# Mixture head of a two-layer encoder: router on un-normalised x, token-major h in single precision, first halves during the last projection

## The chip, the cores and the metric

The kernel runs on one core of one Trainium2 chip. The time is that of the whole program on the device, in microseconds. Of the engines, TensorE (PE, with its weight loads PEld) multiplies, VectorE (DVE) and ScalarE (ACT) work element by element, SyncE (SP) issues the loads of the weights, and GpSimd (POOL) a few small ones.

## The reference

One sequence of 256 tokens, width 1024, all in float32, goes through two layers. Layer 0 ends in a dense SwiGLU, layer 1 in a mixture of eight SwiGLU experts of width 3584, two per token. The part that matters here is the end of layer 1:

```python
x = x + merged @ w_o[layer]
hf = rmsnorm(x, ffn_norm_g[layer])     # x * rsqrt(mean(x*x) + EPS) * g, per token
logits = hf @ w_router + b_router
top_val, top_idx = lax.top_k(logits, 2)
top_w = softmax(top_val)
gate = sum(one_hot(top_idx, 8) * top_w[..., None], axis=-2)
for e in range(8):
    out = out + gate[..., e:e + 1] * ((silu(hf @ w1[e]) * (hf @ w3[e])) @ w2[e])
x = x + out
```

## The kernel before, in words

**Precision.** A product of float32 operands is made as three reduced-precision products (fp32r): each operand is split into a high half and the rest, and `mm3` adds hi x hi, hi x lo, lo x hi. Weights arrive in chunks of 1 MB in six slots of `raw` (SyncE, `expert_loads`), are split in pieces of 128 x 1024 by ScalarE (high half, `whi`) and VectorE (low half, `wlo`), and lie in four slots, so that a piece can be split once the piece four before it is used. Three pieces (`LEAD - 1`) are split ahead of the block in work.

**Order.** The trunk follows one list of steps (`steps(l)`), written out by hand; each engine walks the same list and does its part of each step. `half0`, `quart1` and so on are parts of a projection block, `evac` takes its result out of PSUM. Activations are stored with channels on the partitions and the 256 tokens in the columns. The blocks of a layer start with the conv gate `g` and the conv input `a`, made from x times the gain and scaled afterwards by the token's root; then `bkv` (keys and values), from the normalised h (`merged`, halves `hhi` and `hlo`). `spread` puts the tokens' roots into all partitions by four rows of single-precision matmuls, `rb` copies them out, `norm` makes h. The layer ends in the blocks `wo0` and `wo1`, which are added to x.

**The head of the mixture** (between `wo1` and the experts). Squares and their sums over channels (`square`, `sumsq`), the roots and their spread, h; 16 transposes of h to token-major form; the router's matmuls; the split of token-major h into three bf16 parts (`part`, lines 750, 1185, 754, 1191); on VectorE the two largest logits of each token, the mask and, after five small matmuls (position of each token in its expert's list), `posm`; a selection matrix for the first expert; the transposes of x for the residual. `keep_warm` matmuls fill TensorE's pauses.

**An expert's round** (`Fori(0, E)`, lines 1616 to 1680 on TensorE). At most 128 tokens of the expert are gathered: `gather` multiplies token-major h by the selection matrix, with all bf16 parts, 8 channel tiles x 2 token tiles x 3 parts. The result is split again (lines 772, 773, 861). Then 84 pieces of weights: blocks of `w1`, `w3`, `w2`, 512 hidden columns each, seven of each kind. `turn_up` transposes the hidden tile, `scatter` adds the previous expert's rows back. The gather for the next expert stands in TensorE's order between the last `turn_up` and the last `w2` block:

```python
if (w, j) == ("w2", EJ - 1):
    turn_up(b, e, EJ - 1)
    gather(b, e, 2)
```

At a round's end ScalarE and VectorE take out the down projection, scaled by the gate (lines 817 and 1302), after three splits for the next round (inside a conditional, absent in the last round).

## Time and profile before

| | |
|---|---|
| median of 3 runs | 1744.57 us (1740.95 to 1745.63) |
| the profiled execution | 1738.46 us, its span 1736.7 us |
| TensorE busy | 1709.3 us, 98% |
| VectorE, ScalarE busy | 1445.3 us (83%), 1226.0 us (71%) |
| moved by DMA | 470.58 MB, mean 271 GB/s |

Times in rows are microseconds from the start of the span unless marked ns. A matmul's duration is from its start to its modelled end, longer than the distance to the next matmul's start, which is what a stream of them costs. A single-precision (f32 on both sides, not split) matmul appears as two rows, a transpose as one.

### The profile page before, as it was taken

To read this page: it belongs to the slowest core of one execution; us is meant where nothing else is said; L and a number is where in the kernel's file an instruction comes from. 1 tells how busy PE (TensorE), PEld (TensorE's weight loads), DVE (VectorE), ACT (ScalarE), POOL (GpSimd) and SP (SyncE) were. 2 spreads that over 40 slices of the span, in tenths; PEclk is the share of its full clock that TensorE was granted. 3 is DMA by queue.
4 is the path that set the end of the run, shared out by engine and by line. 5 is a ranking of instruction groups with operands and counts; after the bars stand their busy time and mean duration, and the time that the engine had idled before them with its cause. 6 is when DMAs were issued, how large, how long until landed. Compare 5 with 4: busy or idle time off the path is not lost.

```text
span 1736.7 us, 29123 instructions
## 1 busy us (share of the span) xinstructions
PE 1709.3 (98%) x10584; PEld 1509.9 (87%) x10584; DVE 1445.3 (83%) x1742; ACT 1226.0 (71%) x1537; POOL 47.1 (3%) x71
## 2 busy tenths in 40 slices
PE   9999999999999999999999999999999999999997
PEld 9989999999998999888888888888888788788886
DVE  6898776555689887699899899899898998898996
ACT  5587665444567765578878878778787887878784
POOL 1120000000013000000000000000000000000000
PEclk9999999999999999999999999999999999999998
DMA  9545454555545445299999999999999999999993
GB/s 307 185 154 171 156 188 168 179 195 175 166 155 149 146 152 172 95 342 373 338 348 387 325 350 379 336 361 361 333 361 371 328 367 348 340 371 341 349 376 140
DMA packets 206381, 470.58 MB, mean 271 GB/s; under 512 B 8048, under 2 KB 12448, under 8 KB 206304
## 3 DMA queue, kind: packets, MB, share of 16 engines
q1 hardware_dynamic: 203504, 462.89, 75.5%
q0 software_dynamic: 2688, 6.54, 1.7%
q8 instruction: 53, 0.87, 0.2%
q14 instruction: 24, 0.20, 0.0%
q10 hardware_dynamic: 112, 0.08, 0.0%
HBM read 468.42 MB, written 1.06 MB: 270 GB/s over the span
## 4 chain that ended last, share of the span: by engine, by line
PE 91%; DVE 4%; ACT 2%; issue 2%; ACTq 0%; DVEq 0%
PE bank L1338 28%; PE bank L1340 27%; PE bank L1339 27%; DVE wlo L844 1%; PE bank L1628 1%; PE bank L1616 1%; PE bank L1480 1%; PE bank L1511 1%; ACT whi L741 1%; PE bank L1496 1%; PE bank L1449 1%; PE bank L1571 1%; PE bank L1654 1%; PE bank L1655 0%; PE bank L1433 0%
## 5 line engine op out<-in xcount | busy, mean ns | idle before, releaser
L844 DVE TENSOR_TENSOR wlo<-raw,whi 128x1024 fp32r<-128x1024 f32 x878 | 1035.9, 1220 | 193.2 <-ACT whi L528 118.7
L741 ACT ACTIVATE whi<-raw 128x1024 fp32r<-128x1024 f32 x672 | 695.7, 1061 | 131.0 <-PE bank L1340 130.9
L1338 PE MATMUL bank<-whi,act 128*128 128x512 f32 x1344 | 531.0, 395 | 9.5 <-DVE wlo L844 7.7
L1340 PE MATMUL bank<-whi,act 128*128 128x512 f32 x1344 | 523.9, 390 | 0.0
L1339 PE MATMUL bank<-wlo,act 128*128 128x512 f32 x1344 | 523.7, 390 | 0.0
L1338 PEld LDWEIGHTS bank<-whi,act 128*128 128x128 f32 x1344 | 252.4, 188 | 67.3 <-DVE wlo L844 15.4
L1340 PEld LDWEIGHTS bank<-whi,act 128*128 128x128 f32 x1344 | 252.3, 188 | 53.4
L1339 PEld LDWEIGHTS bank<-wlo,act 128*128 128x128 f32 x1344 | 252.6, 188 | 50.1
L528 ACT ACTIVATE whi<-raw 128x1024 fp32r<-128x1024 f32 x206 | 213.1, 1055 | 92.6 <-PE bank L1340 90.7
L1338 PE MATMUL bank<-hhi,whi 128*128 128x256 f32 x896 | 257.6, 287 | 0.0
L1339 PE MATMUL bank<-hlo,whi 128*128 128x256 f32 x896 | 253.4, 283 | 0.0
L1340 PE MATMUL bank<-hhi,wlo 128*128 128x256 f32 x896 | 253.3, 283 | 0.0
L1338 PE MATMUL bank<-act,whi 128*128 128x256 f32 x672 | 191.8, 285 | 0.2
L1339 PE MATMUL bank<-act,whi 128*128 128x256 f32 x672 | 190.1, 283 | 0.0
L1340 PE MATMUL bank<-act,wlo 128*128 128x256 f32 x672 | 190.1, 283 | 0.0
L1338 PEld LDWEIGHTS bank<-hhi,whi 128*128 128x128 f32 x896 | 171.6, 192 | 8.6 <-issue 7.9
L1339 PEld LDWEIGHTS bank<-hlo,whi 128*128 128x128 f32 x896 | 171.7, 192 | 0.0
L1340 PEld LDWEIGHTS bank<-hhi,wlo 128*128 128x128 f32 x896 | 171.6, 192 | 0.0
L1338 PEld LDWEIGHTS bank<-act,whi 128*128 128x128 f32 x672 | 128.9, 192 | 3.0 <-issue 2.1
L1339 PEld LDWEIGHTS bank<-act,whi 128*128 128x128 f32 x672 | 128.9, 192 | 0.1
L1340 PEld LDWEIGHTS bank<-act,wlo 128*128 128x128 f32 x672 | 128.9, 192 | 0.0
L930 DVE SCALAR_TENSOR_TENSOR conv<-vpad,par,conv 128x256 f32<-128x256 f32 x240 | 108.5, 501 | 0.0
(194 smaller groups left out, 1302.6 us busy)
## 6 DMA issues: line engine op xcount, KB each, us to landing
raw<-in_moe_w SPq DMA_DIRECT2D x336, 1024.0 KB, 7.2
raw<-in_w_in SPq DMA_DIRECT2D x50, 1024.0 KB, 5.2
raw<-in_ffn_w SPq DMA_DIRECT2D x33, 1024.0 KB, 5.1
raw<-in_w_o SPq DMA_DIRECT2D x8, 1024.0 KB, 5.2
raw<-in_wb_w_out SPq DMA_DIRECT2D x4, 1024.0 KB, 5.2
raw<-in_na_w_out SPq DMA_DIRECT2D x4, 1024.0 KB, 5.1
raw<-in_conv_w_out SPq DMA_DIRECT2D x4, 1024.0 KB, 5.2
bias<-bias_scratch POOLq DMA_DIRECT2D x16, 192.0 KB, 3.5
```

What stands on the lines that cost most here:

```text
L528: sc.activation(whi[:, slot * PIECE:(slot + 1) * PIECE], raw[:, r:r + PIECE], ACT.Copy).then_inc(hi_ready, 1)
L741: sc.activation(whi[:, s * PIECE:(s + 1) * PIECE], raw[:, r:r + PIECE], ACT.Copy).then_inc(hi_ready, 1)
L844: dv.tensor_tensor(wlo[:, w], raw[:, r:r + PIECE], whi[:, w].bitcast(F32), ALU.subtract).then_inc(lo_ready, 1)
L930: ins = dv.scalar_tensor_tensor(tile(conv, mt), v, w, tile(conv, mt), ALU.mult, ALU.add)
L1338: pe.matmul(out, ahi, bhi, start=first, stop=False, skip_group_check=True)
L1339: pe.matmul(out, ahi, blo, start=False, stop=False, skip_group_check=True)
L1340: return pe.matmul(out, alo, bhi, start=False, stop=last, skip_group_check=True)
L1449: ins = pe.matmul(auxbank(key)[:, o:o + 2], sq[:, i * S + t * P:i * S + (t + 1) * P], blk64[:, ::HD], start=True, stop=True, skip_group_ch ...
L1480: ins = pe.matmul(auxbank(k)[:, t * S:(t + 1) * S], qk[off:off + 64, q * S + t * P:q * S + (t + 1) * P], qk[off:off + 64, kk * S:(kk + 1) ...
L1496: ins = pe.transpose(b[:, kb * S + t * P:kb * S + (t + 1) * P], big[:, o:o + P], ident)
L1511: ins = pe.matmul(auxbank(k)[off:off + 64, 0:S], v, pT[:, (h % 2) * 512 + kb * S:(h % 2) * 512 + (kb + 1) * S], start=kb == 0, stop=kb == ...
L1571: pe.matmul(bank[7][:, 0:P], vpad[:, 0:P], vpad[:, P:2 * P], start=True, stop=True)
```

## The change

- The head: token-major copies are made of x, not of h. The router multiplies x by router weights into which the norm's gain is folded (`prepare_router`), and the logits are scaled by the token's root afterwards. Sums of squares come from ScalarE's accumulator in token-major form (`first_tokens`); one row of the gain is loaded to all partitions. Token-major h is written once, in float32, and the gather multiplies it in single precision. The same copies serve as residual.
- Transposes, router matmuls, copies and squares of the first four channel tiles, the clears and three expert weight splits move between the quarters of `wo1` (steps `token0` and `ahead`).
- A SiLU of one column runs ahead of the expert loop. The gather's result is signalled and split in two halves.
- In both layers' first norm: `spread`, `rb` and the scaling of `g` come before the first quarter of `a`, the norm behind that quarter, and the sigmoid's further scaling after the norm; `bkv` waits for h two channel tiles at a time.

```diff
...
-              + do("quart0", "a") + do("spread", "rms1") + do("rb", "rms1") + do("quart1", "a") + do("evac", "g")
-              + (do("tables", "t5") if l == 0 else []) + do("norm", "rms1") + do("quart2", "a") + do("quart3", "a")
-              + do("evac", "a"))
+              + do("spread", "rms1") + do("rb", "rms1") + do("scaled", "g") + do("quart0", "a") + do("norm", "rms1")
+              + do("quart1", "a") + do("evac", "g") + (do("tables", "t5") if l == 0 else []) + do("quart2", "a")
+              + do("quart3", "a") + do("evac", "a"))
...
-        last = (do("square0", "rms2") + blk("wo1", *do("sumsq0", "rms2"))
-                + do("square1", "rms2") + do("warm", 6) + do("sumsq1", "rms2") + norm("rms2"))
+        last = (do("quart0", "wo1") + do("quart1", "wo1") + do("token0", "rms2") + do("quart2", "wo1") + do("quart3", "wo1")
+                + do("ahead", "w1") + do("evac", "wo1"))
...
+            def first_tokens():
+                sc.activation(stat[:, 92:93], stat[:, 92:93], ACT.Sqrt)
+                sc.wait_ge(xtok_half, 1)
+                for t in range(2):
+                    sc.activation(gates[:, t * D:t * D + 512], bank[t][:], ACT.Copy)
+                    ins = sc.activation(conv[:, t * 512:(t + 1) * 512], bank[t][:], ACT.Square, accum_out=sumsq[:, t:t + 1])
+                ins.then_inc(token_squares, 1)
...
-            for t in range(2):
-                for i in range(2):
-                    w = slice(t * D + i * 512, t * D + (i + 1) * 512)
-                    ins = sc.activation(part[0][:, w], bank[2 * t + i][:], ACT.Copy)
-                ins.then_inc(part_ready[0], 1)
...
+            sc.wait_ge(xtok_done, 1)
+            sc.activation(sq[:, 0:512], bank[6][:], ACT.Square, accum_out=sumsq[:, 2:3]).then_inc(token_squares, 1)
+            sc.wait_ge(xtok_copied, 1)
+            sc.activation(sq[:, 512:1024], bank[7][:], ACT.Square, accum_out=sumsq[:, 3:4]).then_inc(token_squares, 1)
+            sc.wait_ge(square_sum, 1)
+            sc.activation(rms_tok, rms_tok, ACT.Sqrt, scale=1.0 / D, bias=eps).then_inc(token_root, 1)
...
+            sc.wait_ge(e_top, 1)
+            sc.activation(stat[:, 92:93], stat[:, 42:43], ACT.Silu)
...
-                    act_evac.wait(dv, (l, "g"))
-                    v = gates[:, 0:PIECE].rearrange("p (m t) -> p m t", t=S)
-                    own(dv.tensor_tensor(v, v, rb.unsqueeze(1).broadcast_to([P, 4, S]), ALU.mult))
...
+                if name == "g":
+                    act_evac.wait(dv, key)
+                    v = gates[:, 0:PIECE].rearrange("p (m t) -> p m t", t=S)
+                    own(dv.tensor_tensor(v, v, rms_of[l, "rms1"].unsqueeze(1).broadcast_to([P, 4, S]), ALU.mult))
...
+            def prepare_router():
+                dv.wait_ge(moe_con, 32)
+                fold_gain = pcol("ffn_g", KT, KT).unsqueeze(2).broadcast_to([P, KT, E])
+                dv.tensor_tensor(wr_gain.rearrange("p (k e) -> p k e", k=KT), wr.rearrange("p (k e) -> p k e", k=KT), fold_gain,
+                                 ALU.mult).then_inc(router_ready, 1)
+                dv.memset(act[:, 6400:6656].bitcast(F32), 0.0)
+                clear_y(0)
+                dv.memset(posm, 0.0)
+                own(dv.memset(gate, 0.0))
...
-                    for dst in (act[:, 6144 + t * P:6144 + (t + 1) * P], select16[:, t * P:(t + 1) * P]):
-                        ins = dv.tensor_scalar(dst, iota[:, b * P:(b + 1) * P],
-                                               posm[:, 16 * t + x:16 * t + 16][:, bass.ds(e, 1)], None, ALU.is_equal)
+                    ins = dv.tensor_scalar(act[:, 6144 + t * P:6144 + (t + 1) * P], iota[:, b * P:(b + 1) * P],
+                                           posm[:, 16 * t + x:16 * t + 16][:, bass.ds(e, 1)], None, ALU.is_equal)
...
-            def part_rest(t):
-                dv.wait_ge(part_ready[0], t + 1)
-                for i in range(2):
-                    w = slice(t * D + i * 512, t * D + (i + 1) * 512)
-                    ins = dv.tensor_tensor(big[:, w], bank[2 * t + i][:], part[0][:, w], ALU.subtract)
-                ins.then_inc(rest_ready, 1)
-            def part_last(t):
-                w = slice(t * D, (t + 1) * D)
-                dv.wait_ge(part_ready[1], t + 1)
-                dv.tensor_tensor(part[2][:, w], big[:, w], part[1][:, w], ALU.subtract).then_inc(part_ready[2], 1)
+            def normalised_tokens(half):
+                for t in range(2):
+                    w = slice(t * D + half * 512, t * D + (half + 1) * 512)
+                    ins = dv.scalar_tensor_tensor(big[:, w], gates[:, w], rms_tok[:, t:t + 1], gain_row[:, half * 512:(half + 1) * 512],
+                                                  ALU.mult, ALU.mult)
+                ins.then_inc(htok_ready, 1)
...
-            for q in range(LEAD - 1):
-                expert_split(0, 0, q)
-            part_rest(0)
-            part_rest(1)
+            dv.wait_ge(xtok_done, 1)
+            dv.tensor_copy(gates[:, D + 512:2 * D], bank[7][:]).then_inc(xtok_copied, 1)
+            dv.wait_ge(token_squares, 2)
+            dv.tensor_copy(gates[:, 512:D], bank[6][:]).then_inc(xtok_ready, 1)
+            dv.wait_ge(token_squares, 3)
+            dv.tensor_tensor(rms_tok, sumsq[:, 0:2], sumsq[:, 2:4], ALU.add).then_inc(square_sum, 1)
+            dv.wait_ge(token_root, 1)
+            own(dv.reciprocal(rms_tok, rms_tok))
...
-                ins = dv.tensor_tensor(lg[:, tokhalf(t, E)], bank[6][:, tokhalf(t, E)], pcol("b_r", 0, E), ALU.add)
+                ins = dv.scalar_tensor_tensor(lg[:, tokhalf(t, E)], bank[4][:, tokhalf(t, E)], rms_tok[:, t:t + 1], pcol("b_r", 0, E),
+                                              ALU.mult, ALU.add)
...
-            part_last(0)
-            part_last(1)
+            dv.wait_ge(gain_loaded, 16)
+            dv.wait_ge(xtok_ready, 1)
+            normalised_tokens(0)
...
             select(0, 0, 0)
+            normalised_tokens(1)
+            own(dv.tensor_reduce(stat[:, 94:95], bank[5][:, 16:24], AX.X, ALU.max))
+            dv.tensor_copy(stat[:, 95:96].bitcast(I32), stat[:, 94:95]).then_inc(flag_ready, 1)
...
-                    if name == "bkv":
-                        h_lo.wait(pe, (l, "rms1", (k + PIECE // ncol - 1) // 2))
...
+                        if name == "bkv" and k % 2 == 0:
+                            h_lo.wait(pe, (l, "rms1", k // 2))
...
+            def tokens(ks, out):
+                for k in ks:
+                    for t in range(2):
+                        ins = pe.transpose(out[t][:, (k % 4) * P:(k % 4 + 1) * P], xT[:, k * S + t * P:k * S + (t + 1) * P], ident)
+                return ins
+            def router(ks):
+                for k in ks:
+                    for t in range(2):
+                        ins = pe.matmul(bank[4][:, t * E:(t + 1) * E], xT[:, k * S + t * P:k * S + (t + 1) * P],
+                                        wr_gain[:, k * E:(k + 1) * E], start=k == 0 and t == 0, stop=k == KT - 1,
+                                        skip_group_check=True)
+                return ins
...
+                    elif kind == "token0":
+                        pe.wait_ge(router_ready, 1)
+                        for i in range(2):
+                            x_ready.wait(pe, (1, "rms2", i))
+                        tokens(range(4), bank[0:2]).then_inc(xtok_half, 1)
+                        router(range(4))
...
+            for i in (2, 3):
+                x_ready.wait(pe, (1, "rms2", i))
+                ins = tokens((2 * i, 2 * i + 1), bank[6:8])
             ins.then_inc(xtok_done, 1)
-            keep_warm(10, bank[7])
+            router(range(4, KT)).then_inc(logits_done, 1)
+            keep_warm(12, bank[0])
...
-                        for i in range(3):
-                            ins = pe.matmul(out, part[i][:, t * D + k * P:t * D + (k + 1) * P], select16[:, t * P:(t + 1) * P],
-                                            start=(t, i, k % 4) == (0, 0, 0), stop=(t, i) == (1, 2), skip_group_check=True)
-                ins.then_inc(m["gather_done"], 1)
+                        ins = pe.matmul(out, big[:, t * D + k * P:t * D + (k + 1) * P], sel[t].bitcast(F32),
+                                        start=(t, k % 4) == (0, 0), stop=t == 1, skip_group_check=True)
+                    if k % 4 == 3:
+                        ins.then_inc(m["gather_done"], 1)
...
+                    keep_warm(5, bank[0])
                     pe.wait_ge(flag_ready, 1)
-                    for k in range(KT):
-                        ins = pe.transpose(bank[6 + k // 4][:, (k % 4) * P:(k % 4 + 1) * P], xT[:, k * S + P:(k + 1) * S], ident)
-                    ins.then_inc(xtok_done, 1)
-                pe.wait_ge(xtok_ready, 2)
...
+                                    if (w, j) == ("w1", 0) and k % 4 == 0:
+                                        pe.wait_ge(m["elo"], at(2, 1 + k // 4, b, e, GATHERS))
...
```

## Rows read from the trace of the kernel before

**Rows 1.** Stages: busy time and count of each engine, granted clock, DMA share, GB/s.
```profile
0.00:701.60 701.60, 695.40 (x5614) 670.16 (x5615) 525.74 (x805) 422.52 (x671) 47.14 (x71) 1.00 0.54 176
701.60:728.00 26.40, 23.17 (x213) 22.36 (x211) 20.76 (x56) 14.90 (x22) 0.00 (x0) 0.94 0.13 41
728.00:1723.50 995.50, 987.77 (x4752) 815.61 (x4752) 894.75 (x875) 787.30 (x843) 0.00 (x0) 1.00 0.96 347
```
**Rows 2.** Waits in total: us, times, longest.
```profile
PEld bank L1338 <- DVE wlo L844: 15.4, 23, 1.3
```
**Rows 3.** Timeline at the seam of two expert rounds: start, us, engine, line.
```profile
851.65 1.27 ACT L817 ACTIVATE act<-bank,stat 128x512 fp32r<-128x512 f32 x2 [0.30 <-PE bank L1340]
852.93 1.28 ACT L741 ACT_TABLE_LOAD   x1
852.98 1.40 DVE L1302 SCALAR_TENSOR_TENSOR act<-bank,stat,act 128x512 fp32r<-128x512 f32 x2
854.23 3.91 ACT L741 ACTIVATE whi<-raw 128x1024 fp32r<-128x1024 f32 x4
855.30 0.39 PE L1340 MATMUL bank<-whi,act 128*128 128x512 f32 x1
855.32 4.63 DVE L844 TENSOR_TENSOR wlo<-raw,whi 128x1024 fp32r<-128x1024 f32 x4 [0.94 <-ACT whi L741]
856.60 0.50 PE L1338 MATMUL bank<-whi,act 128*128 128x512 f32 x1 [0.91 <-DVE wlo L844]
858.37 1.28 ACT L806 ACT_TABLE_LOAD   x1 [0.24 <-PE bank L1340]
862.53 0.50 PE L1338 MATMUL bank<-whi,act 128*128 128x512 f32 x1 [0.15 <-DVE wlo L844]
```
**Rows 4.** Timeline of TensorE: the first row of a gather, and what follows it.
```profile
843.24 0.22 PE L1616 MATMUL bank<-pT,conv 128*128 128x128 bf16 x1
...
845.89 0.48 PE L1338 MATMUL bank<-whi,act 128*128 128x512 f32 x1
```
**Rows 5.** Timeline of TensorE: spread of key norms, transposes.
```profile
107.95 1.95 PE L1466 MATMUL bank<-con,sq 128*128 128x128 f32 x16
109.74 1.04 PE L1496 MATMUL bank<-con,big 128*128 128x128 f32 x8
```
**Rows 6.** Groups by shape: busy us, mean ns, idle before: spread's weight loads.
```profile
L1466 PEld LDWEIGHTS bank<-con,sq 128*128 128x128 f32 x40 | 4.9, 191 | 0.2
```
**Rows 7.** Timeline of the head.
```profile
701.61 1.50 PE L1441 MATMUL bank<-con 128*128 128x128 f32 x12
701.81 1.29 DVE L1011 TENSOR_TENSOR xT<-xT,bank 128x512 f32<-128x512 f32 x2 [9.14 <-PE bank L1340]
...
710.24 3.64 PE L1585 MATMUL bank<-bias,merged 128*128 128x8 f32 x32
713.73 1.95 PE L1590 MATMUL bank<-con,xT 128*128 128x128 f32 x8
...
715.73 0.23 DVE L1204 TENSOR_TENSOR vC<-bank,par 128x8 f32<-128x8 f32 x2
717.82 0.17 DVE L1214 TENSOR_TENSOR vC<-vC 128x16 f32<-128x16 f32 x1
...
727.97 0.49 PE L1338 MATMUL bank<-whi,act 128*128 128x512 f32 x1 [1.80 <-DVE act L861]
```
**Rows 8.** Groups by shape: a copy out of PSUM, a scale-and-multiply.
```profile
L772 ACT ACTIVATE act<-bank 128x512 fp32r<-128x512 f32 x9 | 5.4, 598 | 22.6 <-PE bank L1616 22.6
L1028 DVE SCALAR_TENSOR_TENSOR qk<-qk,stat,bank 128x512 f32<-128x512 f32 x4 | 2.8, 744 | 0.0
```
**Rows 9.** A stretch of the head, columns as in rows 1.
```profile
713.70:716.00 2.30, 2.30 (x13) 2.30 (x13) 2.27 (x7) 1.22 (x2) 0.00 (x0) 0.51 0.88 309
```
**Rows 10.** Timeline of TensorE ahead of the key/value block, both layers.
```profile
37.36 0.30 PE L1338 MATMUL bank<-whi,hhi 128*128 128x128 f32 x1 [0.36 <-DVE hlo L861]
...
477.54 0.30 PE L1338 MATMUL bank<-whi,hhi 128*128 128x128 f32 x1 [1.47 <-DVE hlo L861]
```

More of the change, by code:

```diff
@@ L163, in steps @@
     do = lambda kind, *n: [(kind, (l, x)) for x in n]
-    norm = lambda n: do("roots", n) + do("warm", 3) + do("spread", n) + do("warm", 9) + do("norm", n)
     attend = lambda g: do("scores", g) + do("probs", g)
@@ L306, in build_trunk @@
         idx = vC[:, 160:176].bitcast(U32)
-        part = [t.bitcast(BF16) for t in (conv[:, :], sq[:, :], vpad[:, 0:1024])]
-        select16 = pT[:, 0:P].bitcast(BF16)
+        gain_row = vpad[:, 0:D]
+        wr_gain = bias[:, 512 + KT * E:512 + 2 * KT * E]
+        sumsq = stat[:, 64:68]
+        rms_tok = stat[:, 68:70]
         xg_hi, xg_lo = act[:, 0:KT * S], act[:, KT * S:2 * KT * S]
@@ L689, in walk @@
                         lift(key, int(kind[-1]))
+                    elif kind == "token0":
+                        first_tokens()
+                    elif kind == "ahead":
+                        for q in range(LEAD - 1):
+                            expert_split(0, 0, q)
                     elif kind == "roots":
@@ L972, in evacuate @@
                 elif name == "a":
-                    act_evac.wait(dv, (l, "g"))
                     if l == 0:
@@ L1098, in walk @@
                         norm(key)
+                    elif kind == "token0":
+                        prepare_router()
+                    elif kind == "ahead":
+                        for q in range(LEAD - 1):
+                            expert_split(0, 0, q)
                     elif kind == "fold":
                         fold(key)
+                    elif kind == "scaled":
+                        scaled(key)
                     elif kind == "tables":
@@ L1600, in _ @@
+            pe.matmul(bank[5][:, E:2 * E], ones, mask[:, 0:E], start=True, stop=False, skip_group_check=True)
+            pe.matmul(bank[5][:, E:2 * E], tri, mask[:, E:2 * E], start=False, stop=True, skip_group_check=True)
+            pe.matmul(bank[5][:, 2 * E:3 * E], ones, mask[:, 0:E], start=True, stop=False, skip_group_check=True)
+            pe.matmul(bank[5][:, 2 * E:3 * E], ones, mask[:, E:2 * E], start=False, stop=True,
                       skip_group_check=True).then_inc(pos_done, 1)
-            keep_warm(6, bank[6])
+            keep_warm(3, bank[0])
```

133 lines of the change are left out of this document (45 added, 88 removed).

## Prediction

> **What bounds the kernel now.** I first cut the execution into stages. In the trunk (0 to 701.6 us) and in the expert loop (728 to 1723.5 us) TensorE is busy 99% of the time [rows 1]; between them lies a head of 26.4 us in which it is busy with small things and with warming matmuls. So two things count: how long the head is, and what TensorE does in one expert's round, eight times. The waits say who TensorE waited for: the low halves of weights made by VectorE, 15.4 us in 23 waits by the row of its weight loads [rows 2]. DMA is busy 96% of the loop [rows 1], but ScalarE, its only consumer, nowhere waits for a DMA there.
>
> The timeline at the seam of two rounds shows those waits [rows 3]. An activation-table load (1.28 us) sits at the top of each round ahead of the split of piece 3. VectorE starts its half at 855.32, TensorE restarts at 856.60, 1.30 us after its last start instead of 0.227: 1.07 us lost, plus 0.11 in a slow first matmul (gap 0.34). A second load, ahead of the SiLU (858.37), delays the next pieces: a gap of 0.54 and again 0.34 at 862.53, 0.42 us lost.
>
> **Gather, slower.** Now 48 bf16 matmuls take from 843.24 to 845.89: 2.65 us, 0.055 each [rows 4]. After, 16 single-precision matmuls of 128 columns, each with other weights. The same shape is in the spread of the key norms: 8 such matmuls stand as 16 rows (a single-precision matmul is two instruction pairs) and take 107.95 to 109.74, 1.79 us, 0.224 each [rows 5]. So 16 cost 3.58 us, +0.93 per gather. The gather lies in TensorE's order between the last turn and the last down block, and nothing hides it: 8 x 0.93 = **+7.4 us** (the ninth, first gather is in the head). By the Trainium skill ("TensorE: Matmul & The Clock Gate", section on the back-to-back issue gap) a stream of load-and-multiply pairs at 128 columns runs at some 81 ns each; by that the old gather would be 3.9 us and the change would save here, an estimate from that page of -0.3 us a gather and a total near -25. The trace differs: 0.055 us. The row decides.
>
> Bounds: from below 0.11 us a matmul, if it cost as one pair, the price of the single-precision transposes (8 in 1.04 us, the last one's tail of 0.16 within [rows 5]): 1.8 us a gather. From above 0.191 us a pair, the full duration of a weight load, were it not hidden [rows 6]: 6.1 us a gather. The spread is the same operation with the same operands' types, so I take it.
>
> **Table loads in the loop, gone.** The change runs a SiLU ahead of the loop. Before, the loop is entered with the table of Exp and comes round with that of SiLU, so its top needs a load and its first SiLU another. After, both ways in carry SiLU's. That a joining of ways with the same table needs no load is seen before: the copies after the conditional at each round's end (851.65) have none [rows 3]. Then at the seam: the scaled copies end at 852.92, the split of piece 3 takes 1.06 (to 854.0), VectorE is at the low half of y until 854.38 and makes piece 3's low half by 855.55; TensorE wants it at 855.53. What is late next is thus VectorE, by 0.05 to 0.15. Gain 7 seams x 1.05 = 7.3 us. The second load's 0.42 goes whole, as ScalarE then has piece 7 split by 859 and TensorE wants it at 861: 8 x 0.4 = 3.2. Together **-10.5 us**; bounds 0 and -11.7. The longer gather harms no split, since all later pieces move with TensorE.
>
> **Splitting the gather's copies in halves, and dropping the bf16 selection,** saves VectorE 0.56 us a round and shortens its way to the last down block; TensorE waits for neither there, so nothing. If the cover failed it would show as a wait of the down block: 0.9 us of margin.
>
> **Head, shorter.** Let E be TensorE's end of the last projection (701.61 before). Before, from there to the first expert matmul (727.97) it is 26.36 us [rows 7]. Inside the projection 1.68 us of sums of squares are replaced by 8 transposes (0.11 each) and 8 router matmuls; 32 such rows took 3.49 us to the next start [rows 7], so 16 take 1.75; together 2.65: E is **0.97 us later**. ScalarE's first copies and squares, the gain fold, the clears (2.1 us) and three expert splits lie in the projection, where VectorE now idles 9.14 us [rows 7]; the third low half is due about when the block ends. The steps behind E:
> - x sums 0.69 and 0.6: E+1.5; four transposes after each half: last copies available E+2.3; router matmuls end E+3.8 (logits at E+4.05).
> - VectorE copies one bank, ScalarE squares the other, then they swap, 0.68 against 0.6 plus 0.19 for the accumulator each; add, square root, reciprocal, with hand-overs: E+4.8.
> - logits to mask: 715.73 to 717.99 before, 2.26 [rows 7]: E+7.1. Exp and its loads lie beside it.
> - position matmuls as before, 1.2 us: E+8.35; two normalising operations (not shown at 512 columns from SBUF; the like one from PSUM takes 0.744 [rows 8], so I take that) lie ahead of them on VectorE and end a little later, E+8.75; positions, issue and two selections: E+10.
> - gather, first half 1.79: E+12; second half after h's second half (E+11.5): E+13.8; copy 0.6 and low half 0.69 of the first half [rows 8]: E+13.9, but five warming matmuls (1.1) run on TensorE till E+14.9; the second low half is there at E+15.4, needed two pieces later.
> So the first expert matmul is at E+14.95 against 26.36, less 0.97: -10.4. After TensorE's sparse stretch the granted clock was 0.51 for a while [rows 9], and this head too has thin matmuls; I allow 0.5: **-9.9 us** (bounds: -6, if the gather meets the half clock and takes 3.6 more; -12, if the hand-overs are shorter). The router alone off the un-normalised x is what lets it run beside the roots; the three weight splits moved out and the three-part split of h (four operations on each engine) are the rest.
>
> **First norm of each layer.** The low parts of h come 0.51 and 1.63 us late for the key/value block (idle 0.36 and 1.47 [rows 10], and 0.15 each by which a matmul's modelled end lies behind the place of the next start). After, the norm no longer stands behind the gate's sigmoid, its table load and the 1.2 us scaling, and starts some 6 us earlier; the scaling moves to where VectorE waits. The spread is moved ahead of a quarter of the block; its root comes from sums taken a quarter earlier, as much cover as a quarter (2.9 us) gives. The key/value block then waits last for its own weights' low half, which by the same durations is there before the block starts. **-2.1 us** (bounds 0, -2.1). The bias tables leave VectorE some 5 us later; their first user is 30 us away. The one DMA added (a row of gains, on GpSimd's queue, after the last convolution tap) has 50 us to land.
>
> **Sum.** +7.4 - 10.5 - 9.9 - 2.1 = **-15.1 us**, on a profiled execution of 1738.46 us (span 1736.7, 1.8 around it): 1723.4. The median of the runs is 1744.57, 6.1 above that execution; I give the forecast on the median: 1729.5 (-0.87%). Its own range by the bounds is -19 to -10: 1725 to 1735.
>
> **Rivals.**
> - *The loads stay.* If the loop's top is treated as unknown because a way comes from behind, the 10.5 us are not gained and +7.4 stands: -4.6, 1740. For it: the top of the very first round has a load though a copy needs no table; against it the copies after the conditional. 0.19.
> - *Single-precision weight loads not hidden in the gather,* 0.191 a pair instead of 0.112: 9 x 32 x 0.079 = +22.8, so +7.7 in all, 1752: slower. It turns the sign from 0.164 us a pair on. For it: each matmul has fresh weights; against it the spread, which has too. 0.07.
> - *The gather's matmuls cost one pair,* as the transposes: 9 x 1.8 less: -31, 1713. The rule in the Trainium skill ("FP8 and Floating Point Precision", section on TensorE precision) that true single precision makes four passes speaks against it, and the spread agrees: 0.224 is four times 0.056. 0.04.
> - *DMA becomes the bound.* It is 96% busy at 347 GB/s over the loop. If it can give no more, a round cannot be shorter than now; then the loop's net -3.1 is lost: -12, 1732.5. For it: the share; against it: no wait of ScalarE for a load. It would need the round to fall by far more than my 0.4 us. 0.08.
> - The forecast: 0.62.
>
> **How the numbers follow.** A change under 0.3% (5.2 us) can't be told from none here. The forecast, the DMA rival, the one-pair rival and, by the spread of sizes, a third of the first rival are faster: 0.81. The rest of that rival is within 0.3%: 0.12. The weight-load rival is slower: 0.07. The range takes in the forecast's own and the first rival: 1722 to 1741.
>
> **What would show it.** Gather: 32 rows from start to next block 3.6 us. No table load in ScalarE's rows between the first and the last round; the seam's gap under 0.4 us, a round of about 124.1 instead of 124.5. First expert matmul some 16 us behind the end of the last projection block. No gap ahead of the key/value block in either layer. It is wrong if a load remains in the loop, if the gather's pairs take over 0.13, or if a chain of short VectorE operations in the head is longer than I counted.

## The result, and the profile after

The changed kernel takes 1720.78 us (median of 4 runs, 1720.42 to 1721.11) against 1745.04 us of the kernel before beside it (4 runs, 1740.95 to 1745.63): a ratio of 0.9866, 95% interval 0.9849 to 0.9883, 24.3 us less. The forecast was 1729.5 us in a range of 1722 to 1741: the sign was right, the size too small, and the time lies below the range.

On the two profiled executions the difference is smaller: 1738.46 us before, 1720.76 after, 17.7 us less, where the sum said 15.1. So two things have to be found: what the sum mis-sized, and why the medians differ by 6.6 us more than the profiled executions do.

The stages after, with the columns of [rows 1]:

```profile
0.00:701.33 701.33, 696.96 (x5622) 671.77 (x5622) 531.29 (x813) 428.00 (x680) 47.30 (x72) 1.00 0.55 177
701.33:715.64 14.31, 12.63 (x109) 11.93 (x107) 10.76 (x40) 6.08 (x12) 0.00 (x0) 1.00 0.19 70
715.64:1712.00 996.36, 993.51 (x4635) 825.77 (x4633) 901.62 (x865) 771.68 (x829) 0.00 (x0) 1.00 0.96 347
```

From the end of the last projection to the first expert matmul it is now 14.31 us instead of 26.36 (forecast 14.95). The trunk ends at 701.33 instead of 701.61. From the first expert matmul to the end of the span it is 1719.0 - 715.64 = 1003.36 us instead of 1736.7 - 727.97 = 1008.73. The three differences, -0.28, -12.05 and -5.37, make the 17.7. DMA has the same 0.96 and 347 GB/s as before, in a loop that is shorter.

The head after, in the timeline (start, us, engine, line, operation):

```profile
701.53 1.28 DVE L1012 TENSOR_TENSOR xT<-xT,bank 128x512 f32<-128x512 f32 x2 [0.49 <-PE bank L1353]
702.28 1.26 PE L1532 MATMUL bank<-con,xT 128*128 128x128 f32 x8 [0.78 <-DVE xT L1012]
703.37 1.85 PE L1539 MATMUL bank<-bias,xT 128*128 128x8 f32 x16
...
705.74 0.36 DVE L1215 SCALAR_TENSOR_TENSOR vC<-bank,stat,par 128x8 f32<-128x8 f32 x2
707.96 0.17 DVE L1226 TENSOR_TENSOR vC<-vC 128x16 f32<-128x16 f32 x1
708.12 1.41 DVE L1200 SCALAR_TENSOR_TENSOR big<-gates,stat,vpad 128x512 f32<-128x512 f32 x2
708.19 0.39 PE L1618 MATMUL bank<-vC,bias 128*128 128x8 f32 x2 [0.19 <-DVE vC L1226]
...
710.95 3.81 PE L1640 MATMUL bank<-act,big 128*128 128x128 f32 x32 [0.71 <-DVE act L1192]
714.60 1.28 PE L1454 MATMUL bank<-con 128*128 128x128 f32 x10
715.64 0.48 PE L1351 MATMUL bank<-whi,act 128*128 128x512 f32 x1
```

With E at 701.33, the logits are formed at E+4.4 (forecast 4.05 at the earliest, 4.8 with the root), the mask at E+6.6 (7.1), the gather starts at E+9.6 (10), and the last five warming matmuls (ten rows) stand ahead of the first expert matmul as foreseen.

Two consecutive gathers, each with the first matmul behind it; then the three table loads of ScalarE that remain from the last projection on, all ahead of the loop (count, busy us, mean ns, idle before); then the waits for low halves, as in [rows 2] (us in total, times, longest):

```profile
830.34 3.74 PE L1640 MATMUL bank<-act,big 128*128 128x128 f32 x32
833.84 0.48 PE L1351 MATMUL bank<-whi,act 128*128 128x512 f32 x1
...
954.15 3.74 PE L1640 MATMUL bank<-act,big 128*128 128x128 f32 x32
957.64 0.48 PE L1351 MATMUL bank<-whi,act 128*128 128x512 f32 x1
```

```profile
L697 ACT ACT_TABLE_LOAD x1 | 1.3, 1283 | 0.0
L767 ACT ACT_TABLE_LOAD x1 | 1.3, 1283 | 0.0
L769 ACT ACT_TABLE_LOAD x1 | 1.3, 1283 | 0.0
```

```profile
PEld bank L1351 <- DVE wlo L846: 2.6, 8, 0.7
```

A gather takes 3.50 us (32 rows; 2.65 before [rows 4]), each of its 16 matmuls 0.219. No load is left in the loop. At the seam TensorE's matmuls now start at 843.25, 843.49 and 843.83: a gap of 0.34 is all that is left of the 1.30 us of [rows 3]. From one gather to the next it is 123.81 us.

### The profile page after: what moved, and what is told of

Read it like the earlier page. It is cut to its first block, busy times and chain, and to the rows that moved or that the text cites. A ratio compares the mean times of both kernels' runs of the same rounds, so it can differ in the third digit from the quotient of the medians.

```text
span 1719.0 us, 28665 instructions
## 1 busy us (share of the span) xinstructions
PE 1703.5 (99%) x10360; PEld 1509.5 (88%) x10360; DVE 1444.7 (84%) x1718; ACT 1205.8 (70%) x1520; POOL 47.3 (3%) x72
## 4 chain that ended last, share of the span: by engine, by line
PE 97%; DVE 1%; ACT 1%; DMA 0%; issue 0%; SPq 0%; DVEq 0%; ACTq 0%
PE bank L1351 29%; PE bank L1352 29%; PE bank L1353 29%; PE bank L1640 2%; PE bank L1653 1%; PE bank L1493 1%; PE bank L1524 1%; PE bank L1509 1%; PE bank L1462 1%; PE bank L1679 1%; PE bank L1680 1%; DMA raw<-in_w_in 0%; PE bank L1479 0%; PE bank L1446 0%; DVE big L896 0%
```

## The experiments

All times are medians; each kernel ran beside runs of the kernel before on the same chip: 1745.75 (the first four kernels: parts 1, 2 and the first of 3), 1744.55 (parts 4, 5 and the first of 6), 1745.17 (the second of 3, of 6 and the first of 7) and 1746.07 (the last). The kernel after has its 4 runs from the first measurement alone, so a comparison with it crosses batches, between which the medians of the kernel before lie 1.5 us apart; differences from it of 1 to 2 us are not to be trusted to the tenth.

**1. The kernel before, unchanged, profiled again.**

> The kernel before, unchanged, for a second profile. Runs of it lie between 1738.5 and 1745.6 us, while four runs of the changed kernel lie within 0.7 us. If the 6 us between its fastest and its other runs are stretches of TensorE at the lower granted clock, this profile shows more or longer such stretches than the first one (one of 3.4 us in the head). If they come from the seams of the expert rounds, the round's length differs from 124.54 us. If neither, the difference is spread or lies at the ends of the execution.

It took 1745.52 us (1736.48 to 1749.66, 10 runs; ratio 0.9996, 0.9975 to 1.0018). Its profiled execution had a span of 1747.9 us, 11.2 more than that of the first profile. The same window of both, first the one profiled here, then the first profile of the kernel before (columns as in [rows 1]):

```profile
477.00:497.00 20.00, 18.53 (x93) 18.40 (x92) 11.01 (x17) 7.20 (x11) 0.00 (x0) 0.57 0.32 106
```

```profile
477.00:497.00 20.00, 19.46 (x166) 19.49 (x167) 17.33 (x29) 11.49 (x15) 0.00 (x0) 1.00 0.54 169
```

Granted clock 0.57 against 1.00, 93 matmuls against 166. This is the stretch right behind the idle 1.47 us ahead of the key/value block of layer 1 [rows 10]. In this execution that block, and the spread of the key norms behind it, stand here:

```profile
478.63 0.30 PE L1338 MATMUL bank<-whi,hhi 128*128 128x128 f32 x1 [1.47 <-DVE hlo L861]
...
506.69 0.60 PE L1466 MATMUL bank<-con,sq 128*128 128x128 f32 x4
```

The idle time is the same 1.47 us in both executions. In this one TensorE then runs for 17.07 us at the lower level, 1.2 GHz instead of 2.4. At the block's start it is 1.09 us behind the first profile (478.63 against 477.54), at the spread 8.93 (506.69 against 497.76): the stretch costs 7.8 us, close to the estimate that half the clock costs half of 17.07 us. The forecast rested on an execution in which it had not happened. Three short stretches at 0.5, of 3.4 us each, are in this execution too, at 66.5, 725.3 and 738.9; together with the one of [rows 9] the trace has five (that one is at 715.0 here).

The mean clock of each run tells how common this is. The kernel before ran 84 times beside or in these experiments, and its times fall into two groups, with none between 1741.28 and 1744.05 us: 24 at a mean clock of 0.994 to 0.998 (median 1738.25), 60 at 0.989 to 0.993 (median 1746.14). The groups lie 7.9 us apart, as far as one long stretch costs. Most of the 60 have 0.992, the first profile 0.996; the 0.004 between are some 14 us at half clock (an estimate: 0.004 x 1744 us x 2). Where the low clock lies in the other 59 no trace shows; the one profiled here, the slowest of its ten, has the short stretches besides.

**2. The table loads alone: the kernel before with a SiLU ahead of the loop, and the kernel after without it.**

```diff
             sc.activation(stat[:, 42:44], stat[:, 40:42], ACT.Exp).then_inc(e_top, 1)
+            sc.wait_ge(e_top, 1)
+            sc.activation(stat[:, 92:93], stat[:, 42:43], ACT.Silu)
```

> The kernel before with a SiLU of one column ahead of the expert loop, and nothing else. Theory (the loop's two table loads go, each had a gap of TensorE behind it: 1.18 and 0.42 us at the seam): 7 x 1.15 + 8 x 0.42 = 11.4 us less, round 124.54 to 123.0, no table load inside the loop; the load moved ahead of the loop may cost up to 1.3 us once. Rival (the loads stay because the loop's top is entered from behind): same time as before.

> The changed kernel without the SiLU ahead of the loop. Theory: the two loads come back, round 123.81 to 125.4 us (1.58 more), 12 us more in all, about 1733. Rival: the loads were no part of the gain; same time as the changed kernel, 1721.

The first took 1735.16 us (10 runs, 0.9938 of the kernel before, 0.9917 to 0.9960), 10.4 less than the unchanged kernel of part 1. The second took 1732.13 (7 runs, 1731.65 to 1733.08), 11.35 more than the kernel after. Its loads are back (count, busy us, mean ns, idle before):

```profile
L693 ACT ACT_TABLE_LOAD x8 | 10.3, 1283 | 0.1
L806 ACT ACT_TABLE_LOAD x8 | 10.3, 1283 | 2.0 <-PE bank L1351 2.0
```

The step "table loads in the loop, gone" (-10.5) is confirmed from both sides. The rounds say it more sharply, since no low clock lies in them: from the second gather of the trace to the last, seven rounds, it takes 872.00 us before (843.24 to 1715.24) and 861.36 with the SiLU (854.24 to 1715.60), 1.52 less a round. The ten runs of the first kernel lie in two groups too: seven from 1735.02 to 1738.53 at a mean clock of 0.990 to 0.992, three from 1726.40 to 1727.74 at 0.997 or 0.998, with medians 8.7 us apart. Its profiled execution is of the upper group and shows the clock at 0.57 in the same window. The second kernel, which has the new norm, has one group: all seven within 1.5 us, at 0.996 or 0.997.

**3. Single-precision h and gather alone, in the kernel before.** The copies out of PSUM go to `big` in float32, the three-part split and the bf16 selection are gone:

```diff
-                        for i in range(3):
-                            ins = pe.matmul(out, part[i][:, t * D + k * P:t * D + (k + 1) * P], select16[:, t * P:(t + 1) * P],
+                        ins = pe.matmul(out, big[:, t * D + k * P:t * D + (k + 1) * P], sel[t].bitcast(F32),
```

> The kernel before with h kept token-major in one single-precision copy (four copies by ScalarE) and 16 single-precision matmuls a gather in place of the three bf16 parts and 48 matmuls; the rest of the head as before. Theory: a gather costs 3.50 instead of 2.65 us, nothing hides it, 8 x 0.85 = 6.8 us more in the loop; the head loses the four operations of the split on VectorE and two on ScalarE on its path, 2.4 + 1.2 us of VectorE's row of work at least, so 3 to 5 us less there. In all +2 to +4. Rival (the gather lies under a wait for the split of the last turned tile, and its length is free): 3 to 5 us less in all.

1750.48 us (9 runs; ratio 1.0037, 1.0013 to 1.0060): slower by 4.7, by itself. The medians mix the two groups here too (five of these nine runs are at 0.990 to 0.993); the two profiled executions, both of the group with the higher clock (0.997 and 0.996), have spans of 1742.9 and 1736.7, 6.2 apart. The gathers cost their 7, and of the head little comes back: VectorE had the mask at 716.24 instead of 717.99, but the position matmuls stood behind warming matmuls on TensorE, at half clock:

```profile
715.68 2.99 PE L1433 MATMUL bank<-con 128*128 128x128 f32 x20
718.51 0.29 PE L1587 MATMUL bank<-vC,bias 128*128 128x8 f32 x2
```

So I took eight of the ten warming matmuls there away (`keep_warm(10, bank[7])` to `keep_warm(2, bank[7])`):

> The kernel before with h in single precision and the single-precision gather (as in the earlier run that gave 1750.5), and with 2 warming matmuls instead of 10 ahead of the position matmuls. In that run the mask was ready at 716.24, 1.6 us earlier than in the kernel before, but the 20 warming instructions, at half clock, held TensorE until 718.51. Theory: they were the bound there, so the positions now follow the mask at 716.3 and the head is 2.1 us shorter: 1748 to 1749, still above the kernel before since the dearer gathers cost 7. Rival: something else holds the positions (or the clock stays low for longer without the warming): 1750 to 1752.

Its timeline of TensorE at the same place:

```profile
715.52 1.06 PE L1433 MATMUL bank<-con 128*128 128x128 f32 x4
716.37 0.52 PE L1587 MATMUL bank<-vC,bias 128*128 128x8 f32 x2
...
719.75 3.81 PE L1607 MATMUL bank<-act,big 128*128 128x128 f32 x32 [0.41 <-DVE act L1172]
```

And two windows of it, columns as in [rows 1], in the first expert block:

```profile
727.10:730.50 3.40, 3.40 (x10) 2.70 (x9) 2.26 (x2) 2.00 (x2) 0.00 (x0) 0.52 0.03 5
731.00:735.00 4.00, 4.00 (x19) 3.29 (x18) 2.45 (x2) 3.29 (x4) 0.00 (x0) 1.00 0.79 270
```

1749.33 us (10 runs; 1.0028, 1.0011 to 1.0046). The gather starts 1.80 us earlier (719.75 instead of 721.55): the warming had been the bound. But the window rows show a clock of 0.52 at 727, in the first expert matmuls, where the other kernel had 1.00; ten matmuls start in 3.4 us where the next four microseconds have 19. Half of 3.4, 1.7 us, is what that takes back by estimate. Both theories were half right, and the spans of the two profiled executions differ by 0.4 only.

**4. The first norm alone, in the kernel before.** The order of steps and the waits of `bkv` as after:

```diff
+              + do("spread", "rms1") + do("rb", "rms1") + do("scaled", "g") + do("quart0", "a") + do("norm", "rms1")
+              + do("quart1", "a") + do("evac", "g") + (do("tables", "t5") if l == 0 else []) + do("quart2", "a")
```

> The kernel before with the first norm's new order and the key/value block's finer waits alone. The second profile of the kernel before has a stretch of 17.07 us at the lower clock that begins in that block of layer 1, where TensorE had idled 1.47 us; the first profile has none, and the changed kernel none. Theory (the idle time there is what lets the clock fall): the idle is gone, the stretch too in every execution, median 1745.75 to about 1735.5 with a spread of some 2 us instead of 13. Rival (only the 2.1 us of idle are gained, the clock falls in some executions for another reason): median about 1743.6, spread as before.

**And the clock without the norm:** six warming matmuls into the pause ahead of `bkv` in layer 1, two in layer 0, the pause itself left as it is:

```diff
-    return (first + blk("bkv") + do("half0", "bq") + do("sums", "bks") + do("roots", "bks") + do("half1", "bq")
+    return (first + do("warm", 6 if l else 2) + blk("bkv") + do("half0", "bq") + do("sums", "bks") + do("roots", "bks") + do("half1", "bq")
```

> The kernel before with six warming matmuls ahead of the key/value block in layer 1 (two in layer 0), nothing else: TensorE waits as long as before, but busy. Theory (a fall of the clock costs most there, not the idle): no 17 us stretch, median about 1738, spread small. Rival (the idle itself is the loss): same time as before, 1745.7, or 0.5 us more.

The norm alone gives 1737.06 us (12 runs; 0.9975, 0.9959 to 0.9992), the warming alone 1738.15 (12 runs; 0.9972, 0.9956 to 0.9987). The medians are 7.5 and 6.4 below the kernel before, and both trace windows have the clock at 1.00; the kernel with the warming first, then the one with the norm:

```profile
477.00:497.00 20.00, 19.88 (x170) 19.72 (x170) 17.33 (x29) 11.61 (x15) 0.00 (x0) 1.00 0.53 168
```

```profile
477.00:497.00 20.00, 20.00 (x173) 20.00 (x173) 16.57 (x28) 9.65 (x13) 0.00 (x0) 1.00 0.58 191
```

The warming fills the pause, and the block starts no earlier than in [rows 10] (477.65 against 477.54):

```profile
476.03 1.50 PE L1441 MATMUL bank<-con 128*128 128x128 f32 x12
477.65 0.30 PE L1338 MATMUL bank<-whi,hhi 128*128 128x128 f32 x1
```

So what the warming gains is clock alone. Of its 12 runs none is in the upper group (0.994 to 0.997), of the 23 runs of the kernel before beside it 12 are. That is the missing term: about 6 us on the median. (By the ratios the gain of each is 4 to 5 us, since the kernel before has runs of both groups; the two intervals reach from 1.4 to 7.7.) The norm's idle time should have given 2 us more, and its median is only 1.1 below the warming's, 1.6 above what the theory expected: its trace has three short stretches at half clock, 3.4 us each, at 65.7, 506.0 and 714.2, where the first profile of the kernel before has only one, at 713.7.

**5. The kernel after with the old first norm.**

> The changed kernel with the first norm's order and the key/value block's waits as before. Theory: the idle is back, the stretch at the lower clock is back in most executions: fastest about 1722.6, median 1728 to 1731, spread some 10 us. Rival (the head's new form is what steadied the time): 1722.9 in all executions.

1725.60 us (6 runs), and in two groups: 1722.20, 1722.36, 1722.37 at a mean clock of 0.998, and 1728.83, 1729.91, 1730.67 at 0.992 or 0.993. The median is below the 1728 to 1731 of the theory, since half of the runs and not most are in the upper group. The lower is the kernel after plus 1.6 us, as 2 us of idle time would make it; the upper lies 7.5 above it. So the old order brings back the two groups; the runs of the kernel after agree within 0.7 us, and all 22 runs of kernels with the new norm and the head as in the kernel after (its own 4, 7 without the SiLU, 11 of part 6) have 0.996 or 0.997. This profiled execution is of the lower group and its clock in the window is 1.00. That the upper group's lower clock lies behind `bkv` is inferred from parts 1, 2 and 4, not seen in this kernel.

**6. bf16 parts for the later gathers.** The kernel after gathers in single precision because its head can't afford the split. GpSimd is idle in the loop, so it can make the parts during the first round, and rounds 1 to 7 gather with 48 bf16 matmuls again:

```diff
+            for t in range(2):
+                w = slice(t * D, (t + 1) * D)
+                for op in (lambda: pool.tensor_copy(part[0][:, w], big[:, w]),
+                           lambda: pool.tensor_tensor(big[:, w], big[:, w], part[0][:, w], ALU.subtract),
+                           lambda: pool.tensor_copy(part[1][:, w], big[:, w]),
+                           lambda: pool.tensor_tensor(part[2][:, w], big[:, w], part[1][:, w], ALU.subtract)):
```

> The changed kernel; only the first gather is in single precision. GpSimd, idle in the loop, then splits token-major h into three bf16 parts during the first round, and the later gathers are the old 48 bf16 matmuls; VectorE writes the selection twice. Theory: 8 x 0.85 = 6.8 us less, round 123.81 to 122.96, median about 1714. Rival (a shorter gather uncovers the splits of the last turned tile or slows VectorE's splits while GpSimd works): less than 3 us gained, a new wait at the last down block or long VectorE rows in the first round.

1722.05 us (6 runs; 1721.18 to 1723.01): 1.3 more than the kernel after instead of 6.8 less. The groups of the window 715 to 740, while GpSimd works (busy us, mean ns, idle before):

```profile
L860 DVE TENSOR_TENSOR wlo<-raw,whi 128x1024 fp32r<-128x1024 f32 x12 | 23.8, 2049 | 0.3 <-ACT whi L707 0.3
L1366 PE MATMUL bank<-whi,act 128*128 128x512 f32 x25 | 10.8, 430 | 4.9 <-DVE wlo L860 4.9
L530 POOL TENSOR_TENSOR vpad<-big,sq 128x1024 bf16<-128x1024 f32 x2 | 6.0, 3006 | 0.2
L528 POOL TENSOR_TENSOR big<-big,conv 128x1024 f32<-128x1024 f32 x2 | 5.1, 2572 | 0.2
```

VectorE's split of a piece takes 2.05 us in the mean instead of 1.22, and TensorE, which needs one every 1.36 (six matmuls of 0.227), waits. The later rounds are as hoped, 123.01 us from seam to seam against 123.81. The Trainium skill ("SBUF — State Buffer", section on its two separate sides) says that VectorE and GpSimd have one pair of ports in common, that an instruction of VectorE with two SBUF inputs contends for it with one of GpSimd that reads SBUF, and that whichever starts first holds it to its end. This split has two SBUF inputs; the trace agrees that they contend, as 2.05 against 1.22 shows, and does not tell who held the ports.

So the same work in 16 operations of half the size, one for every four pieces:

```diff
-            for t in range(2):
-                w = slice(t * D, (t + 1) * D)
+            for t in range(4):
+                w = slice(t * D // 2, (t + 1) * D // 2)
+                    pool.wait_ge(lo_ready, NPIECES + 6 + 4 * n)
```

> The kernel after with bf16 parts for the gathers of rounds 1 to 7 again, but GpSimd makes them in 16 operations of half the size, one for every four weight pieces of the first round, instead of in 8 large ones on end. In the run with 8 large ones the later rounds were 0.80 us shorter each than in the kernel after (123.01 against 123.81), and the whole gain was lost in the first round, where VectorE's split of a piece took 2.05 us in the mean instead of 1.22 while GpSimd worked. Theory: VectorE has about 9% of the round idle, so spread over 60 pieces the same GpSimd work hides; the first round is as long as in the kernel after, the others keep their gain: 1714 to 1716 us. Rival: each GpSimd operation delays the piece beside it beyond the slack that TensorE has, however far apart, and the loss stays at 5 to 7 us: 1720 to 1722.

Groups of the window 720 to 812 of this kernel, for the split and one of the GpSimd operations, with TensorE's weight loads:

```profile
L861 DVE TENSOR_TENSOR wlo<-raw,whi 128x1024 fp32r<-128x1024 f32 x64 | 77.7, 1269 | 5.2 <-ACT whi L708 4.5
L528 POOL TENSOR_TENSOR big<-big,conv 128x512 f32<-128x512 f32 x4 | 8.4, 2112 | 16.1 <-DVE wlo L861 16.1
L1367 PEld LDWEIGHTS bank<-whi,act 128*128 128x128 f32 x128 | 24.0, 188 | 5.3 <-DVE wlo L861 0.5
```

1715.04 us (5 runs, 1714.91 to 1716.20; 0.9833 of the kernel before, 0.9812 to 0.9854): 5.7 us below the kernel after, as the theory had it. In the window from 720 to 812 the split takes 1.27 us in the mean, and TensorE's weight loads wait 0.5 us for it. The second gather starts 0.85 us later than in the kernel after (831.19 instead of 830.34): 0.38 of that is there at the first gather already (711.33 instead of 710.95; VectorE writes the selection twice), 0.47 is the first round's. The cheaper gather gives this back, and seven rounds of 0.8 are the gain. GpSimd works longer than in the first attempt, 30.9 us instead of 17.9, and costs the first round these 0.47 us instead of 6.9 (126.26 against 119.39 us between the first two gathers). This is the fastest kernel of the study.

**7. The first halves behind the last projection.**

```diff
-        last = (do("quart0", "wo1") + do("quart1", "wo1") + do("token0", "rms2") + do("quart2", "wo1") + do("quart3", "wo1")
-                + do("ahead", "w1") + do("evac", "wo1"))
+        last = (do("quart0", "wo1") + do("quart1", "wo1") + do("quart2", "wo1") + do("quart3", "wo1")
+                + do("token0", "rms2") + do("ahead", "w1") + do("evac", "wo1"))
```

> The kernel after with the token-major transposes and the router of the first halves moved from the middle of the last projection to behind its end. Theory: TensorE gives up 0.97 us inside the projection, and behind it the eight transposes fit into the 0.95 us in which it waits for the residual additions anyway; what comes later is ScalarE's work on the first halves (2.2 us), which now stands ahead of the squares of the second halves, so the root and the logits come about 0.9 us later: net nothing, 1720.5 to 1721.5. Rival: the early halves carry a large part of the head's gain (some 3 us of transposes, copies and squares come back onto the path): 1723 to 1725.

1729.50 us (4 runs, 1728.33 to 1729.86), 8.7 above the kernel after and outside both theories. Its timeline:

```profile
699.84 0.60 ACT L700 ACTIVATE gates<-bank 128x512 f32<-128x512 f32 x1 [9.82 <-PE bank L1532]
...
701.95 2.96 ACT L693 ACTIVATE whi<-raw 128x1024 fp32r<-128x1024 f32 x3
703.12 3.50 DVE L846 TENSOR_TENSOR wlo<-raw,whi 128x1024 fp32r<-128x1024 f32 x3 [10.63 <-ACT whi L693]
706.53 1.28 DVE L1012 TENSOR_TENSOR xT<-xT,bank 128x512 f32<-128x512 f32 x2
707.27 1.57 PEld L1532 LDWEIGHTS bank<-con,xT 128*128 128x128 f32 x8 [5.88 <-DVE xT L1012]
```

ScalarE's copies of the first halves waited 9.82 us for the moved transposes; the three expert splits stood behind them, VectorE's low halves behind the splits, and the residual additions behind the low halves. They came at 706.53 instead of 701.53, TensorE idled 5.9 us, and from 705 to 715 its clock was 0.50. The theory looked at what the moved step needs and not at what is queued behind it. With the splits first, only the copying out of the block (`evac`) behind the moved step, and one more wait on TensorE, ahead of the warming matmuls, until ScalarE has read the first halves:

> The kernel after with the first halves' transposes and router behind the last projection again, as in the last run (1729.5), but with the first three weight splits of the expert loop left ahead of them in the order, so that neither ScalarE nor VectorE stands behind the moved step. In that run VectorE's residual additions came at 706.53 instead of 701.53, since ScalarE's first copies waited for the moved transposes, the splits stood behind those copies, VectorE's low halves behind the splits and the additions behind the low halves; and from 705 to 715 us TensorE's granted clock was 0.5. Theory: that queue was the whole loss. TensorE then ends the projection near 698.7 instead of 701.33, does the first halves (2.6 us) while VectorE adds, and the second halves start near 701.4 instead of 702.28: 0 to 1 us less than the kernel after, 1719.7 to 1721. Rival: the early halves themselves carry part of the head's gain (copies and squares of ScalarE, 2.2 us, now on the path): 1723 to 1725. A third: the loss was the clock, which falls here too: 1727 to 1730.

The timeline of this kernel, from the residual additions on:

```profile
701.05 1.29 DVE L1012 TENSOR_TENSOR xT<-xT,bank 128x512 f32<-128x512 f32 x2
701.80 1.49 PE L1532 MATMUL bank<-con,xT 128*128 128x128 f32 x8 [0.39 <-DVE xT L1012]
703.08 3.42 PE L1539 MATMUL bank<-bias,xT 128*128 128x8 f32 x16
706.36 4.42 PE L1454 MATMUL bank<-con 128*128 128x128 f32 x24
...
713.28 3.81 PE L1641 MATMUL bank<-act,big 128*128 128x128 f32 x32 [0.72 <-DVE act L1192]
```

1722.41 us (5 runs, 1720.59 to 1723.35; 0.9869, 0.9847 to 0.9892), 1.6 above the kernel after, with ranges that overlap and above the 1719.7 to 1721 of the theory. The added wait shows no idle time (the warming row at 706.36 has none). The queue, with the low clock behind its pause, was 7 of the 8.7 us. The second halves do start 0.48 us earlier than in the kernel after (701.80 instead of 702.28); but with all 32 thin matmul rows of the router and the 16 transposes close together the clock is 0.55 from 702 to 709, the second router takes 3.42 us instead of 1.85, and the gather starts 713.28 instead of 710.95. In the kernel after the pause ahead of the second halves is longer, 0.78 us, and the clock stays at 1.00 from 702 to 709; what it has less of there is thin work. So for the chain of data it hardly matters where the first halves stand; in the projection they leave less thin work in one place. That it is the thin work rather than the pause that goes ahead of the fall is read from these two traces; no run tests either by itself.

## Why the prediction came out too small

- **Putting the sum on the median: this step failed.** It said that the median lies 6.1 us above the profiled execution and added the same 6.1 to the forecast. The kernel after has no such distance (1720.78 and 1720.76). Experiments 1, 4 and 5 show what the distance was: in most executions of the kernel before (60 of 84 by the mean clock) TensorE's clock stays low for some 17 us (seen in one trace of it and in one of the kernel with the SiLU) behind the pause ahead of `bkv` in layer 1, 7.8 us lost, and the change removes the pause. The profiled execution was one of the minority.
- **First norm, -2.1: the same failure seen from the change.** As idle time it was right: in layer 1 the spread of the key norms, the first landmark behind the key/value block, stands at 495.81 instead of 497.76, 1.95 us earlier for both layers together (the kernel before, then the kernel after):

```profile
497.76 0.60 PE L1466 MATMUL bank<-con,sq 128*128 128x128 f32 x4
```

```profile
495.81 0.60 PE L1479 MATMUL bank<-con,sq 128*128 128x128 f32 x4
```

But the pause was priced as idle alone. In the kernel after one short stretch at half clock, in the attention of layer 1, takes back about 0.8 of it in the profiled execution (columns as in [rows 1]; a granted clock of 0.69 over 5.5 us):

```profile
503.00:508.50 5.50, 5.50 (x30) 4.75 (x30) 4.77 (x14) 2.50 (x3) 2.29 (x4) 0.69 0.54 185
```

- **Gather, +7.4: right.** +0.85 each, 8 x 0.85 = 6.8. The nearest row of the same shape [rows 5] gave 0.224 a matmul, 0.219 was measured. The two rivals on its price are out: at 0.11 it would have cost one pair, at 0.38 the loads would have been bare.
- **Table loads, -10.5: right;** -10.4 and +11.35 by experiment 2. The loop as a whole gave -5.4 instead of -3.1. Over the seven rounds from gather to gather it is 872.00 us before, 861.36 with the SiLU alone and 866.77 after (830.34 to 1697.11): the loads gave 10.6 there (forecast 10.2), the gathers took 6.0 of it, and 0.5 to 0.6 is left for the small edits of the round; which of them is open. The waits for low halves went from 15.4 to 2.6 us. The rival "the loads stay" is out.
- **Head, -9.9: mis-sized by a little.** 12.05 less, of which 0.89 is given back in the projection (2.57 us in place of 1.68): -11.2. The half that was set aside for a lower clock wasn't needed (1.00 from 702 to 709; [rows 9] had 0.51), and the chain to the mask was 0.5 shorter. The transposes and router inside the projection took 2.57 us (692.93 to 695.50) where 2.65 was taken.
- **Why the parts of the head belong together:** single-precision h alone made the old kernel slower, since the gathers cost more and warming matmuls held the place that it freed in the head; without them the clock fell elsewhere (experiment 3).
- **DMA as the bound: out.** A round fell by 0.73 us at the same 347 GB/s over the loop, and in experiment 6 by another 0.8.

The terms of the sum themselves were off by 2.6 us on the profiled executions (17.7 instead of 15.1): head 1.3 and loop 2.3 too small, norm 1.0 too large. Without the added 6.1 the forecast would have been 1723.4, and the lower end of its bounds, 19 below 1738.46, at 1719.5, so that the measured 1720.78 lay inside. The larger part of the 8.7 us by which the forecast missed is thus the distance, not the sum.

## What to carry to other kernels

Before a sum made on one profiled execution is put on a median, ask what the distance between them consists of, and look at the mean clock of every run for it; if it is a clock that falls behind a pause, and the change removes the pause, the distance goes too. When a step is moved, follow each engine's own queue behind it: three weight splits behind a moved copy cost 7 us here, with the low clock behind the pause that they made. A helper engine's work can be cheap if it is spread: the GpSimd work that gained nothing in large pieces gained 5.7 us in small ones.

## What the runs showed of the hardware

- The same kernel, the same 1.47 us of idle TensorE, and a clock of 1.00 in one execution and 0.57 over the next 20 us in another; the stretch cost 7.8 us. TensorE had been 99% busy ahead of the pause (76.45 of the 77 us from 400 on). The Trainium skill ("TensorE: Matmul & The Clock Gate", part 1) has the array's clock follow how busy it was recently; the rows agree as far as that each low stretch shown here has a pause or thin matmuls ahead of it (for the one at 503, matmuls of 2 columns from 502.01 on), and they add that the same program meets it in one execution and not in another.
- Behind the eight transposes and 16 router rows of the first halves and a pause of 0.39 us the clock was 0.55 from 702 to 709 in the last experiment, though TensorE is busy all through these 7 us; with the first halves inside the projection and a pause of 0.78 us it was 1.00. Six warming matmuls in the pause ahead of `bkv` kept it at 1.00.
- Single-precision matmuls of 128 x 128 with fresh weights take 0.219 us each in a stream (two rows), 3.50 us for 16; three bf16 matmuls for the same product take 0.166.
- While GpSimd works through 128 x 1024 operations on end, a VectorE subtraction of 128 x 1024 takes 2.05 us instead of 1.22 and up to 3.17.
- A table load costs 1.28 us on ScalarE, and one in the loop's seam cost TensorE 1.07 [rows 3]; both loads of a round together cost 1.52.
